# Stick-breaking attention in two alternating groups of two head pairs, begun ahead of the last projection block, and the modulation's columns by transposes

### Which function is being tuned?

```python
def block(i):                       # fourth mixer (stick-breaking), 16 heads of 64
    q0 = i * TQ
    t = q0 + jnp.arange(TQ)
    qb = lax.dynamic_slice_in_dim(q, q0, TQ, axis=2)
    logits = jnp.einsum('bhqd,bhkd->bhqk', qb, k)
    causal = kpos[None, :] < t[:, None]
    log_om = jnp.where(causal, jax.nn.log_sigmoid(-logits), 0.0)
    between = lax.cumsum(log_om, axis=3, reverse=True) - log_om
    a = jnp.where(causal, jnp.exp(jax.nn.log_sigmoid(logits) + between), 0.0)
    return jnp.einsum('bhqk,bhkd->bhqd', a, v)
...
return (o.astype(u.dtype) * jax.nn.silu(z)) @ w_out
...
mod = jax.nn.silu(c) @ w_ada[l] + b_ada[l]      # second block
shift1, scale1, gate1, shift2, scale2, gate2 = jnp.split(mod[:, None, :], 6, axis=-1)
h = rms_norm_2(x, g_norm1[l]) * (1.0 + scale1) + shift1
...
merged = (jax.nn.sigmoid(gate_na) * (y_na @ w_proj_na[l])
          + jax.nn.sigmoid(gate_mla) * (y_mla @ w_proj_mla[l]))
x = x + gate1 * (merged @ w_out[l])
h2 = rms_norm_2(x, g_norm2[l]) * (1.0 + scale2) + shift2
x = x + gate2 * moe_ffn(h2, ...)
```

### What was edited?

`columns` moves from behind the last projection block to behind the third block, and makes 32 transposes of 128 x 128 (eight groups of four, through the two banks that transposes use) where 64 one-column matmuls stood; DVE reads four columns out of each group with a reduction over the rows that hold the vector. The attention starts ahead of the last projection block: the scores of pairs 0 and 1 are made in banks 4 to 7, then the last block runs in banks 0 to 3, then come the scores of pairs 2 and 3. From there the eight pairs go in groups of two: sums, sums, values, values, then the scores of the group two further on. ACT does exp and ln for one group of two, then the two last exps of that group, and DVE follows the same order. Two SBUF buffers change places (`lom` and `am`), and one entry of the weight stream's count of evictions goes away, since the columns no longer use an accumulator.

```diff
--- before.py
+++ after.py
@@ -370,20 +370,25 @@
         top, total = [small(a, 8).rearrange("p (t h) -> p t h", t=2) for a in (1104, 1112)]
 
         sp_ = [bias_[:, 1536 * q:1536 * q + 1536].rearrange("p (i k) -> p i k", i=4) for q in range(2)]
-        lom = [ob[:, 768 * i:768 * i + 768].rearrange("p (i k) -> p i k", i=2) for i in range(4)]
-        am = [ob[:, 3072 + 768 * i:3840 + 768 * i].rearrange("p (i k) -> p i k", i=2) for i in range(4)]
+        lom = [ob[:, 3072 + 768 * i:3840 + 768 * i].rearrange("p (i k) -> p i k", i=2) for i in range(4)]
+        am = [ob[:, 768 * i:768 * i + 768].rearrange("p (i k) -> p i k", i=2) for i in range(4)]
         stick_psum = psum[:, :].rearrange("p (i k) -> p i k", i=8)
 
         def stick_quad(q):
-            return stick_psum[:, 4 * (q % 2):4 * (q % 2) + 4, 0:384]
+            return stick_psum[:, 4 * ((q + 1) % 2):4 * ((q + 1) % 2) + 4, 0:384]
+
+        def stick_bank(i):
+
+
+            return 2 * ((i + 2) % 4)
 
         def stick_pair(i):
-            return stick_psum[:, 2 * (i % 4):2 * (i % 4) + 2, 0:384]
+            return stick_psum[:, stick_bank(i):stick_bank(i) + 2, 0:384]
 
         def stick_out(i):
 
 
-            return stick_psum[:, 2 * (i % 4):2 * (i % 4) + 2, 384:512].rearrange("p j (t d) -> p t j d", t=2)
+            return stick_psum[:, stick_bank(i):stick_bank(i) + 2, 384:512].rearrange("p j (t d) -> p t j d", t=2)
 
         SH = [(QK[64 * (i % 2):64 * (i % 2) + 64, i // 2, :], QK[64 * (i % 2):64 * (i % 2) + 64, 8 + i // 2, :]) for i in range(16)]
 
@@ -471,7 +476,6 @@
         acc_out.append(fills_of(STREAM))
         STREAM += closing(A["c_w_out"][0])
         STREAM += one(LD)
-        STREAM += [(None, 1, 0)]
         acc_before_D = fills_of(STREAM)
         acc_out.append(fills_of(STREAM))
         STREAM += closing(A["d_w_out"][0])
@@ -872,12 +876,13 @@
 
             def columns():
 
-                a, _b = acc("d")
-                for k, base in enumerate((0, D, 3 * D, 4 * D)):
-                    for d in range(DC):
-                        last = nc.tensor.matmul(a[:, 8 * k + d:8 * k + d + 1], mod[:, base + 128 * d:base + 128 * d + 128],
-                                                cc("pick"), start=True, stop=True)
-                last.then_inc(acc_done, 1)
+                for base in (0, D, 3 * D, 4 * D):
+                    for d in range(0, DC, 4):
+                        b = tr("td")
+                        for j in range(4):
+                            last = nc.tensor.transpose(b[:, 128 * j:128 * j + 128],
+                                                       mod[:, base + 128 * (d + j):base + 128 * (d + j) + 128], ident[:, :])
+                        last.then_inc(tr_done, 1)
 
             def gate_rows():
 
@@ -963,11 +968,12 @@
             project_out(u)
 
             opening()
-            for kind in ("RR",) + ("TT",) * 4 + ("RR",):
-                proj(kind)
+            proj("RR")
             columns()
-            pe.wait_ge(s_qkv, c.up("qkv", 3))
-            for k in ("acc", "tr", "o"):
+            for _ in range(4):
+                proj("TT")
+            pe.wait_ge(s_qkv, c.up("qkv", 2))
+            for k in ("tr", "o"):
                 for i in range(2):
                     pe.wait_ge(*prev[k, i])
 
@@ -976,7 +982,7 @@
                     pe.wait_ge(s_oe, i - 3)
                 for j in range(2):
                     q, k = SH[2 * i + j]
-                    b = banks[2 * (i % 4) + j]
+                    b = banks[stick_bank(i) + j]
                     nc.tensor.matmul(b[:, 0:128], k[:, 128:256], q[:, 128:256], start=True, stop=False, skip_group_check=True)
                     last = nc.tensor.matmul(b[:, 128:384], k[:, 0:128], q[:, 0:256], start=False, stop=False, skip_group_check=True)
                 last.then_inc(s_sc, 1)
@@ -985,7 +991,7 @@
 
                 pe.wait_ge(s_lom, i + 1)
                 for j in range(2):
-                    l_, b = lom[i % 4][:, j, :], banks[2 * (i % 4) + j]
+                    l_, b = lom[i % 4][:, j, :], banks[stick_bank(i) + j]
                     nc.tensor.matmul(b[:, 0:128], tri, l_[:, 0:128], start=False, stop=False, skip_group_check=True)
                     nc.tensor.matmul(b[:, 128:384], tri, l_[:, 128:384], start=False, stop=False, skip_group_check=True)
                     last = nc.tensor.matmul(b[:, 256:384], last_bc(cc("minus"), P)[:, 0, :], l_[:, 0:128],
@@ -995,7 +1001,7 @@
             def stick_values(i):
                 pe.wait_ge(s_am, i + 1)
                 for j in range(2):
-                    x, b = am[i % 4][:, j, :], banks[2 * (i % 4) + j]
+                    x, b = am[i % 4][:, j, :], banks[stick_bank(i) + j]
                     vs = slice(64 * (2 * i + j), 64 * (2 * i + j) + 64)
                     o0, o1 = b[:, 384:448], b[:, 448:512]
                     nc.tensor.matmul(o1, x[:, 0:128], V[:, 1, vs], start=True, stop=False, skip_group_check=True)
@@ -1003,24 +1009,23 @@
                     last = nc.tensor.matmul(o0, x[:, 128:256], V[:, 0, vs], start=True, stop=True, skip_group_check=True)
                 last.then_inc(s_ov, 1)
 
-            for i in range(4):
-                stick_scores(i)
-            for i in range(0, 8, 4):
+            stick_scores(0)
+            stick_scores(1)
+            proj("RR")
+            for i in range(2):
+                pe.wait_ge(*prev["acc", i])
+            stick_scores(2)
+            stick_scores(3)
+            for i in range(0, 8, 2):
+                if i == 4:
+                    pe.wait_ge(s_qkv, c.up("qkv"))
                 stick_sums(i)
                 stick_sums(i + 1)
-                stick_sums(i + 2)
                 stick_values(i)
-                stick_sums(i + 3)
                 stick_values(i + 1)
-                if i == 0:
-                    stick_scores(4)
-                stick_values(i + 2)
-                if i == 0:
-                    stick_scores(5)
-                stick_values(i + 3)
-                if i == 0:
-                    stick_scores(6)
-                    stick_scores(7)
+                if i + 4 < 8:
+                    stick_scores(i + 4)
+                    stick_scores(i + 5)
             project_out(u)
 
 
@@ -1482,14 +1487,13 @@
                 act.wait_ge(s_se, q + 1)
                 nc.scalar.activation(sp_[q % 2], sp_[q % 2], ACT.Ln, bias=onec).then_inc(s_abs, 1)
 
-            for q in range(0, 4, 2):
+            for q in range(4):
                 stick_exp(q)
-                stick_exp(q + 1)
                 stick_log(q)
-                stick_log(q + 1)
-                for i in range(2 * q, 2 * q + 4):
+                for i in range(2 * q, 2 * q + 2):
                     act.wait_ge(s_cum, i + 1)
                     nc.scalar.activation(am[i % 4], stick_pair(i), ACT.Exp).then_inc(s_ae, 1)
+            c.tr += 8
             act.wait_ge(s_ov, 8)
             next_layer(3)
             w_high(6)
@@ -1748,12 +1752,14 @@
                     dve.wait_ge(s_il, c.n["il"])
                 dve.sem_inc(s_uT, 1)
 
-            def evac(dst0, dst1, n=512, scale=None):
+            def evac(dst0, dst1, n=512, scale=None, then=None):
                 a, b, f = acc_in()
                 for dst, x in ((dst0, a), (dst1, b)):
                     last = v.tensor_copy(dst, x[:, 0:n]) if scale is None else \
                         v.tensor_scalar(dst, x[:, 0:n], scale, None, ALU.mult)
                 last.then_inc(f, 1)
+                if then is not None:
+                    then()
                 next_low()
 
             def flat(ap):
@@ -2142,13 +2148,13 @@
 
             project_out(0, combine_A)
 
-            def qkv(blocks, nq, early, after_silu=None):
+            def qkv(blocks, nq, early, after_silu=None, behind_values=None):
 
 
                 for j in range(2):
                     evac(z[:, 0, 512 * j:512 * j + 512], z[:, 1, 512 * j:512 * j + 512])
                 silu_z()
-                evac(V[:, 0, 0:512], V[:, 1, 0:512])
+                evac(V[:, 0, 0:512], V[:, 1, 0:512], then=behind_values)
                 for j in range(blocks):
 
                     a, b, f = acc_in()
@@ -2228,15 +2234,22 @@
             project_out(2)
 
 
-            qkv(4, 8, 2)
-            last_values()
-
-            a, b, f = acc_in()
-            v.tensor_copy(modc, a[:, 0:32]).then_inc(f, 1)
-            own_acc()
-            for k, n in ((0, "g1"), (1, "g2")):
-                link(v.tensor_scalar(gs[:, 8 * k:8 * k + 8], modc[:, 16 * k + 8:16 * k + 16], 1.0, None, ALU.add))
-                link(v.tensor_tensor(gs[:, 8 * k:8 * k + 8], gs[:, 8 * k:8 * k + 8], par[:, PC[n][0]:PC[n][1]], ALU.mult))
+            def columns_in():
+
+
+                for k in range(8):
+                    dve.wait_ge(tr_done, c.tr + 1)
+                    b = banks[4 + c.tr % 2].rearrange("p (j g r) -> p j g r", j=4, g=4)
```

(29 more changed lines are left out.)

### What did one profiled run look like?

One profiled execution on the slowest core, in us unless ns is written; L12 is line 12 of the kernel. 1 busy time (PEld: TensorE's weight loads), 2 busy tenths in 40 slices (PEclk: granted clock), 3 DMA queues, 4 the chain that ended last, 5 costly groups with the idle time before them and its releaser, 6 DMA issues. The chain is left out here.

```text
span 1471.9 us, 18731 instructions
## 1 busy us (share of the span) xinstructions
PE 1339.8 (91%) x7184; PEld 907.3 (62%) x7184; DVE 674.8 (46%) x1459; ACT 420.3 (29%) x786; POOL 101.5 (7%) x131
## 2 busy tenths in 40 slices
PE   5998989999899799995987969997999999999997
PEld 5887755897469557995665558544544544444444
DVE  4575664656465436524367765336122222222223
ACT  4251533435244324315243125101111111111111
POOL 1221041000500000000101100000000000000000
PEclk9989999999899999987999889998999999999999
DMA  8543543657155615453035331301999999999991
GB/s 320 175 172 115 184 162 114 218 197 280 36 200 186 229 46 183 172 178 56 0 129 193 114 115 59 114 10 34 422 422 421 422 422 421 422 421 406 412 405 43
DMA packets 105298, 317.54 MB, mean 216 GB/s; under 512 B 15633, under 2 KB 21009, under 8 KB 84113
## 3 DMA queue, kind: packets, MB, share of 16 engines
q1 hardware_dynamic: 102208, 312.56, 55.8%
q10 hardware_dynamic: 3026, 4.11, 0.8%
HBM read 315.60 MB, written 1.05 MB: 215 GB/s over the span
## 5 line engine op out<-in xcount | busy, mean ns | idle before, releaser
L1320 ACT ACTIVATE weights_high<-ring 128x2048 fp32r<-128x2048 f32 (+2 forms) x78 | 141.4, 1862 | 230.7 <-PE psum L649 66.0
L1710 DVE TENSOR_TENSOR weights_low<-ring,weights_high 128x2048 fp32r<-128x2048 f32 (+2 forms) x78 | 171.7, 2239 | 38.1 <-ACT weights_high L1320 37.4
L649 PE MATMUL psum<-input_high,weights_high 128*128 128x256 f32 x480 | 137.9, 287 | 7.0 <-DVEq L1749 6.2
L649 PE MATMUL psum<-input_high,weights_low 128*128 128x256 f32 x480 | 137.3, 286 | 0.0
L649 PE MATMUL psum<-input_low,weights_high 128*128 128x256 f32 x480 | 137.3, 286 | 0.0
L668 PE MATMUL psum<-ring,uT 128*128 128x512 f32 x304 | 133.3, 599 | 0.9 <-DVEq L1680 0.9
L660 PE MATMUL psum<-weights_high,input_high 128*128 128x512 f32 (+2 forms) x272 | 102.3, 376 | 6.8 <-issue 4.8
L668 PEld LDWEIGHTS psum<-ring,uT 128*128 128x128 f32 x304 | 58.2, 193 | 72.0 <-issue 70.9
L2522 DVE TENSOR_TENSOR y_low<-psum,y_high 128x512 fp32r<-128x512 f32 x54 | 36.0, 689 | 144.2 <-ACT y_high L1535 144.2
L1118 PE MATMUL psum<-gate_up0b,V 128*64 128x512 f32 x224 | 101.5, 596 | 0.0
L1118 PE MATMUL psum<-gate_up0a,V 128*64 128x512 f32 x224 | 101.5, 596 | 0.0
(11 more groups left out here) (376 smaller groups left out, 2568.7 us busy)
## 6 DMA issues: line engine op xcount, KB each, us to landing
gate_up0a<-in_exp_gate_up SPq DMA_DIRECT2D x28, 1024.0 KB, 12.5
gate_up0b<-in_exp_gate_up SPq DMA_DIRECT2D x28, 1024.0 KB, 14.4
gate_up1a<-in_exp_gate_up SPq DMA_DIRECT2D x26, 1024.0 KB, 11.8
gate_up1b<-in_exp_gate_up SPq DMA_DIRECT2D x26, 1024.0 KB, 13.7
ring<-in_w_ada SPq DMA_DIRECT2D x12, 2048.0 KB, 8.2
ring<-in_b_w_in SPq DMA_DIRECT2D x8, 2048.0 KB, 8.7
ring<-in_d_w_in SPq DMA_DIRECT2D x8, 2048.0 KB, 8.8
ring<-in_a_w_in SPq DMA_DIRECT2D x7, 2048.0 KB, 8.8
```

The source lines that it names most:

```text
L649: last = nc.tensor.matmul(bank[:, 256 * f:256 * f + 256], w2_[x][:, d, col + 128 * f:col + 128 * f + 128], in2[y][:, d, :], start=(k == 0) ...
L1320: nc.scalar.activation(w_hi[m % 2][:, x], ring[i][:, x], ACT.Copy).then_inc(s_wh, 1)
L1710: v.tensor_tensor(w_lo[i][:, x], ring[i][:, x], w_hi[m % 2][:, x], ALU.subtract).then_inc(s_wl, 1)
```

### How long did it take before?

| what | value |
|---|---|
| time, median of 3 (lowest to highest) | 1475.25 us (1474.83 to 1476.41) |
| profiled execution, its time / span | 1473.68 us / 1471.9 us |
| PE busy | 1339.8 us (91%) |
| DVE busy | 674.8 us (46%) |
| ACT busy | 420.3 us (29%) |
| mean granted TensorE clock | 0.956 |
| end of the last projection block of the fourth mixer | 648.1 us |
| last matmul of its attention ends | 715.2 us |
| HBM read | 315.60 MB, mean 215 GB/s |

### What was predicted before the run?

PE waits for a serial chain through ACT and DVE: 67.1 us before. Terms of 8.6 and 41.8 make 50.4, a gain of 16.7 at full clock, put at 15 for half-clock sums: 1460.3 us, range 1456 to 1468.

### Did it help?

The kernel now needs 0.97% less time.

| kernel | median us (lowest to highest) | ratio to before, 95% interval | span of the profiled execution, us | mean granted clock |
|---|---|---|---|---|
| before | 1475.3 (1474.83 to 1476.41) | | 1471.9 | 0.956 |
| changed | 1461.2 (1459.98 to 1462.03) | 0.9903 (0.9886 to 0.992) | 1459.2 | 0.967 |

The kernel is 14.1 us faster. The two traces place the difference. The first pair of rows is busy time by stretch as in the earlier trace rows, of before and then of after, from the end of the fourth mixer's third projection block to the moment at which ACT is released by the attention's last values.

The account below looks back on a forecast made before the run.

Parts of the forecast that it names:

- The forecast's sum: Fourth mixer's columns and attention: 8.6 us ahead of the last block's end plus 41.8 behind, 50.4 against 67.1 at full clock.
- its allowance for the clock: PE's sums behind the attention's gaps: some half-clock running loses a little, so the 16.7 us gain was put at 15.
- The columns, the first scores and their wait: Ahead of the last block's end: 5.2 us of transposes with eviction wait, 1.4 first scores, about 2.0 waiting on last keys: 8.6.
- the time behind the last block until the first sums: PE behind the last projection block: 1.9 us for its eviction and 1.5 of scores, 3.4 in all.
- The three periods: Attention's alternating groups of two: three periods of 10.8 us each, at full clock.
- the last values: End of the attention: the last values take 1.3 us.
- The columns: Ahead of the attention: 32 transposes, 5.2 us with the value eviction's wait, replace 11.1 us of one-column matmuls.
- The early start: First attention group: its exp, ln and log hide under the last projection block's 11.6 us.
- The serial chain on ACT: Attention's groups of two: ACT starts an exp only after the previous group's last one, keeping them serial; period 10.8 us.
- The clock in the gaps: PE between attention groups: each period leaves some 3 us idle; half-clock sums lose a little, so gain 15, not 16.7.
- Nothing is given back: Behind the attention: nothing there gives back the gain of 16.7 us at full clock.
- The case that the prediction feared: Attention: gaps hold the clock at half throughout, period 14.4 us, columns 11, about 72 us, time 1480; slower had chance 0.03.

### Why was the prediction right?

The forecast was 1460.3 us (1456 to 1468), 15.0 us less than before; measured were 1461.2 us and 14.1. The gain has two causes: the modulation's columns, as transposes and behind the third projection block, and the attention's start ahead of the last projection block. With the columns changed alone the kernel took 1467.06 us against 1474.05, and the stage was 8.0 us shorter; with the whole change but the early start it took 1465.93, and the stage was 3.7 us longer than with the whole change. The alternation of smaller groups brought nothing that could be measured.

The mechanism was the one that was forecast, but that the number came so near is partly luck. In the traces the stage is only 12.4 us shorter and the span 12.7, where 15.0 were forecast; the other 1.4 us of the 14.1 are differences between executions of one kernel (the profiled one of before took 1473.68 us, the median is 1475.3). Inside the stage, errors of both signs worked against each other. The forecast's sum was 50.4 us at the full clock, 52.1 with its allowance for the clock; the same terms measure about 54.2. The columns, the first scores and their wait took 7.5 us in place of 8.6, and the time behind the last block until the first sums 3.1 in place of 3.4. The three periods took 36.6 in place of 32.4, and the last values 2.4 in place of 1.3.

The stage's time in the traces, from the end of the third projection block to the end of the attention, adds up as follows:

| kernel | stage, us | step |
|---|---|---|
| before | 124.2 | |
| and the columns by transposes behind the third block | 116.2 | -8.0 |
| and groups of two in the new order | 115.5 | -0.7 |
| and the first scores ahead of the last block (the whole change) | 111.8 | -3.7 |
| and PE's gaps filled with unread matmuls | 108.2 | -3.5 |

The shares depend on the order of the steps. The whole change with the 64 one-column matmuls back, in the new place, took 1466.34 us, and its stage 115.5: 3.7 us more than the whole change, and 8.7 less than before. Its third group happened to run at the full clock, and counted alike the transposes are worth 5.4 us there. So 3.7 to 5.4 of the columns' 8.0 us are shown to be the transposes; how much of the rest is the new place stays open, since the move was not run by itself.

- **The columns.** The prediction put 5.2 us of transposes in place of 11.1; they took 4.3. Its sum also took the first scores at the full clock (1.5 us for two pairs), and so it came out: behind 64 one-column matmuls the scores had run at half clock (0.81 us for four instructions), and behind a projection block those four take 0.50. Hence 8.0 us for an exchange worth 6.8 by itself, although the attention then waits 1.56 us for an eviction that the columns had covered.
- **The early start.** The prediction let the first group's absolute value, exp, ln and log step hide under the last projection block. They do: the first sums begin 3.1 us behind that block, with only the eviction's wait (1.47 us) and the next scores ahead of them. With the block ahead of the scores again PE sat idle for 6.45 us there and the first sums ran at half clock. The early start costs 3.2 us ahead of the block (1.57 of waiting for the last keys, the rest scores; 3.4 were foreseen). What remains of it is 3.7 us, or 5.4 if the third group is counted alike, since it ran at the full clock in the kernel without the early start.
- **The serial chain on ACT.** The prediction said that groups of two would still stand in line on ACT and put 10.8 us for a period. The second group's period is 10.66 us. Each group pays its own exp, a table load of 1.28 us, ln, and another load of 1.28 us back to exp, eight loads where four stood. This fits with the 0.7 us that groups of two, without the early start, gained over groups of four; no run changed ACT's order or its loads by themselves. The Trainium skill, in "ScalarE: Activation LUTs", section "Table sets: the hidden batching unit", says that ln and then exp need one load since one set holds both, and prices one load at about 2.7 us. The trace disagrees in both: a load stands ahead of every ln and of every exp behind it, each takes 1.28 us, and from the end of an exp to the start of the ln behind it only 1.31 us pass.
- **The clock in the gaps.** This term was mis-sized. The prediction allowed 1.7 us for sums at half clock behind gaps of 3 us. The gaps were 1.98, 2.07 and 3.59 us; the second group ran at the full clock, but the third group's period was 12.38 and the fourth's 13.54 us, 4.6 us more than two of 10.66. With PE's gaps filled by matmuls that nobody reads the same periods came to 10.72 and 11.68 us, so the excess came from sums at half clock and not from ACT. Why the clock fell in the third group stays open: it was still 1.00 in the first 1.2 us of sums behind the gap of 2.07 us, then 0.50 for 3.4 us, and in two kernels with a part of the change undone a gap of the same size was followed by sums at the full clock throughout.
- **The last values.** The prediction put 1.3 us for them; they took 2.4 (701.10, the end of the last exp, to 703.5). Most of the difference is POOL, which masks each pair's weights between exp and values, 0.77 us that the sum had left out:

```profile
701.17 0.77 POOL L1621 TENSOR_SCALAR_AFFINE_SELECT oraw<-oraw 128x256 f32<-128x256 f32 x2 [2.12 <-ACT oraw L1495]
```

- **Nothing is given back.** The time left behind the stage was 756.6 us before and 755.6 after.

The case that the prediction feared, a clock held at half through all the groups and a slower kernel, did not come: the clock was 1.00 up to the second group, and 0.80 and 0.70 in the last two.

### What carries over to other kernels?

A chain of several engines that starts a stage can be hidden under the last dense block of the stage before it, if the block's PSUM banks and the first group's are kept apart; here this brought 3.7 us of the stage, where splitting the work into smaller alternating groups, which one engine (ACT) still ran one behind the other, brought 0.7. Matmuls of one column cost twice here, by their own time and by the half clock at which the work behind them ran; transposes and small reductions did the same in 4.3 us, where the matmuls took 11.1 in the old place and 8.9 in the new one. And before a serial chain is split into more groups, count what each group pays again: here a table load each way.

### What did the runs show of the hardware?

In 64 one-column matmuls PE was busy without a pause (9.00 of 9.00 us), yet the granted clock fell to 0.79 in that stretch and was 0.56 in the 3.5 us of dense matmuls behind it. So a stretch that the profile shows as fully busy did not keep the full clock here, and the dense block behind such matmuls paid for them too; 32 transposes in the same place ran at 1.00. In the attention, idle gaps of about 2 us (1.98 and 2.07) were followed by the full clock in five cases (the second group of the changed kernel, and the second and third of the two kernels with a part undone) and by half clock in one (the changed kernel's third group, 0.80 over the stretch, 0.50 for 3.4 us of it). Behind a gap of 3.59 us the last group's sums began at half clock in all three of these kernels.
